# Root of the norms applied to a projection's products at their eviction, squares added on VectorE, and transposed layouts

**Trace summary.** The page is one execution under the profiler, slowest core; times in us unless marked ns, Lnnn a source line. Parts: engine busy times, 40 slices in busy tenths (PEclk is TensorE's granted clock), DMA queues, the critical chain, the costliest instruction groups (busy, mean ns, idle before and its releaser), DMA issues.

```text
span 1957.8 us, 30244 instructions
## 1 busy us (share of the span) xinstructions
PE 1794.5 (92%) x12894; PEld 1672.9 (85%) x12894; DVE 537.5 (27%) x861; ACT 495.9 (25%) x901; POOL 266.9 (14%) x337
## 2 busy tenths in 40 slices
PE   5979998999999997999999867999999999999378
PEld 5957887999999996897789666999999999999277
DVE  2332434432232326353333420101011011010262
ACT  4322443322122214343343400101001001010242
POOL 5732202000000003044220211000000000000210
PEclk8989999999999998999999857999999999999589
DMA  3354421222222312314542215686776876864312
GB/s 130 101 148 84 96 86 43 80 92 96 85 90 93 99 59 67 97 55 99 77 101 76 108 44 190 225 287 211 244 254 216 272 224 216 295 200 144 129 41 84
DMA packets 71701, 261.34 MB, mean 133 GB/s; under 512 B 10088, under 2 KB 12640, under 8 KB 71568
## 3 DMA queue, kind: packets, MB, share of 16 engines
q1 hardware_dynamic: 57632, 219.24, 34.8%
q0 software_dynamic: 13952, 40.38, 7.9%
HBM read 237.85 MB, written 21.96 MB: 133 GB/s over the span
## 4 chain that ended last, share of the span: by engine, by line
PE 82%; issue 5%; DVE 4%; ACT 3%; POOL 2%; DMA 2%; POOLq 2%; ACTq 0%; DVEq 0%
PE lin L640 70%; PE aux L640 9%; DVE zreg L1377 2%; DVE h_lo L1374 1%; DMA yrow<-yslot,idxu 1%; PE aux L901 1%; PE aux L893 1%; DVE x L1374 0%; PE aux L892 0%; POOLq L511 0%; POOL xslot L532 0%; PE lin L1007 0%; ACT zreg L1058 0%; PE aux L902 0%; ACT zreg L1060 0%
## 5 line engine op out<-in xcount | busy, mean ns | idle before, releaser
L640 PE MATMUL lin<-h_hi,whi 128*128 128x260 f32 x1664 | 444.9, 288 | 15.1 <-DVE h_lo L1374 14.0
L640 PE MATMUL lin<-h_lo,whi 128*128 128x260 f32 x1664 | 437.6, 285 | 0.0
L640 PEld LDWEIGHTS lin<-h_hi,whi 128*128 128x128 f32 x1664 | 317.9, 191 | 26.8 <-issue 20.5
L640 PE MATMUL lin<-h_hi,wlo 128*128 128x260 f32 x1664 | 337.9, 285 | 0.0
L640 PE MATMUL lin<-zreg,wreg 128*128 128x160 f32 x2304 | 321.2, 301 | 2.3 <-issue 1.6
L640 PEld LDWEIGHTS lin<-zreg,wreg 128*128 128x128 f32 x2304 | 316.8, 191 | 4.3 <-issue 4.2
L640 PEld LDWEIGHTS lin<-h_lo,whi 128*128 128x128 f32 x1664 | 317.6, 191 | 0.0
L640 PEld LDWEIGHTS lin<-h_hi,wlo 128*128 128x128 f32 x1664 | 259.2, 191 | 0.0
L1374 DVE TENSOR_TENSOR wlo<-wreg,whi 128x1024 fp32r<-128x1024 f32 (+2 forms) x152 | 186.5, 1230 | 150.2 <-ACT whi L1014 149.9
L1014 ACT ACTIVATE whi<-wreg 128x1024 fp32r<-128x1024 f32 (+2 forms) x152 | 154.9, 1020 | 92.4 <-DMA wreg<-in_ple_w_gate 38.9
L640 PE MATMUL lin<-gs,wreg 128*128 128x160 f32 x1056 | 151.9, 300 | 0.0
(11 more groups left out here) (283 smaller groups left out, 2294.4 us busy)
## 6 DMA issues: line engine op xcount, KB each, us to landing
wreg<-in_moe_w_gate SPq DMA_DIRECT2D x72, 512.0 KB, 4.3
wreg<-in_moe_w_up SPq DMA_DIRECT2D x72, 512.0 KB, 4.4
wreg<-in_moe_w_down SPq DMA_DIRECT2D x48, 704.0 KB, 5.6
wreg<-in_w_in_slabs SPq DMA_DIRECT2D x44, 512.0 KB, 3.6
wreg<-in_ffn_w_gate SPq DMA_DIRECT2D x22, 512.0 KB, 3.5
wreg<-in_ffn_w_up SPq DMA_DIRECT2D x22, 512.0 KB, 3.5
wreg<-in_ffn_w_down SPq DMA_DIRECT2D x16, 704.0 KB, 4.1
ring_more<-in_moe_w_down SPq DMA_DIRECT2D x16, 704.0 KB, 5.5
```

The source lines that it names most:

```text
L640: return nc.tensor.matmul(out, lhsT, rhs, start=start, stop=stop)
```

**Timings so far.**

- median of 3 runs: 1961.11 us
- the profiled execution: 1959.67 us, span 1957.8 us, granted clock 0.944
- TensorE matmul busy: 1794.5 us (92%)
- VectorE, ScalarE, POOL busy: 537.5, 495.9, 266.9 us
- DMA: 261.34 MB, 133 GB/s over the span

**Reference program.**

```python
def _rms_norm(x, w):
    return x * lax.rsqrt(jnp.mean(x * x, axis=-1, keepdims=True) + RMS_EPS) * w
# per layer i
h = _rms_norm(x, W['norm_mix_pre'][i])
mix = concat([pool(h), mlstm(h), gmlp(h)]) @ W['w_out'][i]      # all three start from h @ W['w_in'][i]
x = x + _rms_norm(mix, W['norm_mix_post'][i])
h = _rms_norm(x, W['norm_ffn_pre'][i])
f = swiglu(h) if i == 0 else moe(h)        # silu(h@wg)*(h@wu) @ wd; layer 1: top 2 of 8 experts
x = x + _rms_norm(f, W['norm_ffn_post'][i])
gate = sigmoid(_rms_norm(x, W['norm_ple'][i]) @ W['ple_w_gate'][i])
x = x + gate * (p[i] @ W['ple_w_proj'][i])
```

**Change tried.** Three parts. (1) At the inputs of win, of gate/up in layer 0 and of PLE, h becomes `x * w` without the root: ScalarE writes the high part with the norm's weight as its scale, VectorE the low part in one operation; the means of that norm stand between the chunks of the first slab, and `rn` is multiplied in by VectorE as it evicts a slab. Exp, Silu and Sigmoid run from SBUF behind that. The gates are computed after slab 0, multiplied by `rn` on VectorE. (2) Squares are added up on VectorE, leaving two chunks' worth of mean matmuls, for the norm behind wout in both layers, the norm behind the last down pass, and the norm between PLE of layer 0 and win of layer 1. The mixture of experts keeps its norm as it was. (3) x, p and the norm weights are passed transposed, y leaves transposed, chunk by chunk; the zeroing of the token buffer is issued after the loop over the heads, and a semaphore takes the place of the drain in that loop. PLE's loop is unrolled.

```diff
 # gpsimd
+            pool.dma_start(cols[:, :], A["columns"]).then_inc(c_in, 16)      # for eight loads of rows
-                if L == 0:
-                    for n in range(NSLOT // P):                  # ahead of the loop over the heads
-                        pool.dma_start(xflat[:, n]..., zeros).then_inc(x_zero, 16)
...
-                        if i == 3:
-                            pool.drain()
+                        if i == 3:
+                            pool.wait_ge(e_mask, hn + 1)
...
+                if L == 0:                                       # behind the loop, ahead of the load of p
+                    pool.memset(ytb[:, :, :], 0.0)
+                    pool.drain()
+                    for n in range(NSLOT // P):
+                        pool.dma_start(xflat[:, n]..., zeros).then_inc(x_zero, 16)
 # tensor
+            def mean_of_sum(N):
+                pe.wait_ge(sq_used, N * DC + DC - 1)
+                for a in range(2):
+                    mm(aux[:, a, 0:HALF], bcol(C_MEAN), two(sq_sum)[:, a], True, False)
+                pe.wait_ge(sq_ready, N * DC + DC)
+                for a in range(2):
+                    last = mm(aux[:, a, 0:HALF], bcol(C_MEAN), two(sq[:, (DC - 1) % 4])[:, a], False, True)
+                last.then_inc(sq_used, 1)
+            def new_h(N, means=None):
+                def ready(k):
+                    pe.wait_ge(h_ready, DC * N + k + 1)
+                    if means is not None and k:
+                        mean(means, k - 1)
+                return ready
-                norm(5 * L)
-                ...                                              # the gates' matmuls
                 for n in range(2 * WIN_P):
-                    slab(q, q % 2, n % 2, DC, h_hi, h_lo)
+                    slab(q, q % 2, n % 2, DC, h_hi, h_lo, None, new_h(3 * L, None if L else 0) if n == 0 else None)
+                    if n == 0:
+                        mean_of_sum(5 * L) if L else mean(0, DC - 1)
+                        gates_of()
                     mixers(L, n)
 # scalar
+            def new_h(N, w, ready, means=None):
+                for c in range(DC):
+                    ready(c)
+                    cp(h_hi[:, c], x[:, c], scale=cols[:, w + c:w + c + 1]).then_inc(h_hi_ok, 1)
+                    if means is not None:
+                        square(means, c, two(x[:, c]))
-                        cp(two(z[:, n]), lin[:, 2 * s:2 * s + 2, 0:HALF]).then_inc(pair_free[s], 1)
...
+                        act.wait_ge(pair_free[0], q + 1)         # gate/up; PLE alike with Sigmoid
+                        nc.scalar.activation(sg, sg, ACT.Silu).then_inc(sg_ok, 1)
 # vector
+            def add_squares(N, c):
+                if 1 <= c < DC - 1:
+                    dve.wait_ge(sq_ready, N * DC + c + 1)
+                    if c == 1:
+                        tt(sq_sum, sq[:, 0], sq[:, 1], ALU.add).then_inc(sq_used, 2)
+                    else:
+                        dve.wait_ge(sq_used, N * DC + c)
+                        tt(sq_sum, sq_sum, sq[:, c % 4], ALU.add).then_inc(sq_used, 1)
+            def low_h(N, w, c):
+                dve.wait_ge(h_hi_ok, N * DC + c + 1)
+                stt(h_lo[:, c], x[:, c], cols[:, w + c:w + c + 1], h_hi[:, c].bitcast(f32), ALU.mult, ALU.subtract).then_inc(h_ready, 1)
+                # in normed, two chunks behind its products: low_h(*h, c - 2)
+                if n == 0:                                       # mixers: the gates
+                    dve.wait_ge(gates, L + 1)
+                    tt(two(rows[:, R_IG]), aux[0:H, 2:4, 0:HALF], two(rn[0:H]), ALU.mult)
+                    tt(two(rows[:, R_F]), aux[32:32 + H, 2:4, 0:HALF], two(rn[32:32 + H]), ALU.mult).then_inc(gates_in, 1)
                     split(q + 1, (q + 1) % 2, s, DC)             # win
+                    dve.wait_ge(pe_slab, q * 2 + (s + 1))
+                    dve.wait_ge(r_ready, 1 + 5 * L)
+                    tt(two(z[:, n]), lin[:, 2 * s:2 * s + 2, 0:HALF], two(rn), ALU.mult).then_inc(pair_free[s], 1)
                     mixers(L, n)
+                                tt(two(sg), lin[:, 0:2, 0:HALF], two(rn), ALU.mult).then_inc(pair_free[0], 1)  # gate/up, PLE
                             tt(two(gt), two(sg), lin[:, 2:4, 0:HALF], ALU.mult).then_inc(pair_free[1], 1)
                             dve.drain()
+                            tt(gt, gt, rn, ALU.mult).then_inc(gt_ok, 1)                                        # gate/up
 # end, on sync
+            for c in range(DC):
+                sp.wait_ge(ple_x, DC * (DEPTH - 1) + c + 1)
+                sp.dma_start(O["y_t"][:, c, :], x[:, c]).then_inc(y_st, 16)
```

More of the change, by code:

```diff
@@ L107, in build @@
         ht = z[:, 12:14]
-        rn = z[:, 14]
+        rn = z[:, 22]
         sg = z[:, 15]
@@ L640, in mm @@
                 return nc.tensor.matmul(out, lhsT, rhs, start=start, stop=stop)
[L642 to L653, removed]
+            pe.wait_ge(c_in, 32)
             def mean(N, c):
@@ L808, in _ @@
             for L in range(DEPTH):
-                norm(5 * L)
[L811 to L815, removed]
-                        o = aux[:, 2 + a, 0:HALF]
-                        mm(o, gwh[:, gk], two(h_hi[:, k])[:, a], k == 0, False)
-                        mm(o, gwh[:, gk], two(h_lo[:, k])[:, a], False, False)
-                        last = mm(o, gwl[:, gk], two(h_hi[:, k])[:, a], False, k == DC - 1)
@@ L820, in _, with gates_of @@
-                last.then_inc(gates, 1)
+                def gates_of():
+                    pe.wait_ge(gw_lo, L + 1)
+                    for k in range(DC):
+                        gk = slice(k * GW, k * GW + P)
+                        for a in range(2):
+                            o = aux[:, 2 + a, 0:HALF]
+                            mm(o, gwh[:, gk], two(h_hi[:, k])[:, a], k == 0, False)
+                            mm(o, gwh[:, gk], two(h_lo[:, k])[:, a], False, False)
+                            last = mm(o, gwl[:, gk], two(h_hi[:, k])[:, a], False, k == DC - 1)
+                    last.then_inc(gates, 1)
@@ L1020, in split, with stream @@
                 cp(whi[:, slot, 0:kc * P], wst[:, slot, 0:kc * P]).then_inc(hi_done, 1)
-            def stream(base, pairs, kc, after, take, table=None, par=None):
+            def stream(base, pairs, kc, after, take, table=None, par=None, flat=False):
                 if table == ACT.Ln:
@@ L1384, in split, with stream @@
                    ALU.subtract).then_inc(lo_done, 1)
-            def stream(base, pairs, kc, after, take, par=None):
+            def stream(base, pairs, kc, after, take, par=None, flat=False):
                 par = base % 2 if par is None else par
@@ L1415, in make_h, with normed @@
                     dve.wait_ge(h_hi_ok, N * DC + c + 1)
-                    dve.wait_ge(ht_ready, N * DC + c + 1)
+                    dve.wait_ge(ht_ready, c + 1)
                     tt(h_lo[:, c], ht[:, c % 2], h_hi[:, c].bitcast(f32), ALU.subtract).then_inc(h_ready, 1)
-            def normed(N, w):
-                for c in range(DC + 1):
+            def normed(N, w, h=None):
+                for c in range(DC + 2):
+                    if h is not None and c >= 2:
+                        low_h(*h, c - 2)
                     if c < DC:
@@ L1548, in _ @@
                 split(0, 0, s, DC)
-            dve.wait_ge(cols_ok, 1)
-            dve.wait_ge(x_ok, DC + 1)
+            dve.wait_ge(c_in, 32)
+            for n in range(4):
+                dve.wait_ge(x_in[n], 16)
             for L in range(DEPTH):
```

289 lines of the change are left out of this document (133 added, 156 removed).

**Estimate beforehand.** TensorE, busy 92% of the span, was taken as the bound, with gains in its gaps and slow clock. The terms summed to -74.85 from 1959.67, giving 1884.8, or 1886 on the median; range 1862 to 1916, its own range 1872 to 1900.

**Outcome.** The kernel now needs 2.6% less time.

The changed kernel takes 1910.39 us (median of four runs, 1909.18 to 1911.69) where the kernel before took 1962.3 beside it: a ratio of 0.9736 (95% interval 0.972 to 0.9753), or 51.9 us less. The forecast was 1886 with a range of 1862 to 1916. The direction and the stated range held; the gain is two thirds of the 74.85 us that the sum promised.

| step | forecast | measured | from, before -> after |
|---|---|---|---|
| start, to slab 1 of layer 0 | -14.0 | -10.9 | 51.55 -> 40.66 |
| win of layer 0, slab 1 to wout | -14.2 | -11.0 | 212.3 -> 201.4 |
| win of layer 1, slab 1 to wout | +6.8 | +10.3 | 191.5 -> 201.8 |
| wout, both layers | -13.0 | -12.9 | 56.0 + 57.4 -> 50.3 + 50.4 |
| wout to gate/up, first slab | -7.7 | -7.4 | 30.0 -> 22.6 |

What follows compares the result with a forecast made beforehand.

Steps and rivals of the forecast that it cites:

- wout: In wout, squares summed on VectorE take six means and p's transposes off TensorE: 6.5 us in each layer, -13.0.
- the transition to gate/up: Layer 0, wout's last mean to gate/up's first slab: second root off the path, 22.3 us against 30.0, -7.65.
- PLE to win: From PLE of layer 0 to win's second slab in layer 1: 19.5 us instead of 31.16, -11.6.
- the end: After the last slab: product, drain, add and one store take 4.1 us instead of 16.48, -12.4.
- The first rival: Interleaved first slabs, each waiting for rounded chunks, run at half clock: +44 us, so 1930; chance 0.13.
- The second rival: The moved zero-fill delays p at wout: up to the old wait of 14.2 us, 1900; chance 0.12.
- the third: Win's evictions queue behind VectorE's mixer waits and stall TensorE: at 1.8 us each slab, 1965; chance 0.06.
- The fourth: Better overlap: head 0's chain shifts with the slabs, VectorE isn't held by POOL's adds: -12 and -12, 1862; chance 0.07.
- Start: Layer 0's start: transposed input and earlier gate weights bring slab 1 to 37.5 from 51.55, -14.0.
- win: In win, moved zero-fill and replaced drain give -20.9 in layer 0; head 0 waiting for later gates costs +6.0 per layer.
- gate/up and down: Rest of gate/up, and down: -3.2, with -4.7 from squares summed on VectorE in the last down pass, less eviction tails.
- PLE: In PLE, -2.8 per layer: first pair -5.75, six later pairs +2.95 for the split queued behind the eviction.

Runs made afterwards that it cites:

- Both runs on PLE: Changed kernel with VectorE's weight split ahead of the eviction from PLE's second pair on, 1898.5 us; then also the first pair's split ahead of the root, 1888.39 us.
- the control: The changed kernel itself, unaltered, run again on the chip of two later runs: 1908.78 us, ratio 0.9718.
- the run with PLE's first pair mended: Changed kernel with PLE's split ahead of the eviction, and ScalarE splitting the second pair's gate slab ahead of the root: 1888.39 us, ratio 0.9626.

**Why the prediction was right, and where it was wrong.**

The direction was right, and for the reason given: the gaps at the transitions shrank, and VectorE's new work stayed hidden in win, though not in PLE. That 1910 lies in the stated range is in part luck. The forecast's own range ended at 1900; the range to 1916 was there for rivals 1 and 2, which did not come about, and what filled it were other costs, listed below.

**Right, with its size:** wout, the transition to gate/up, PLE to win, the end. These are chains of few operations whose rows stood in the trace of before: the transition's pair took 4.33 us (4.68 forecast), the end 4.04 (4.1). The six means and the transposes of p add up to 6.4 in each layer rather than the 6.5 of the sum.

**The first rival**, interleaved slabs at half clock, did not come about. In the stretch behind wout the first two chunks ran slow (the first matmuls of the first took 0.42 us each, those of the third 0.28), the last ones at full level, 0.72 and 0.88 us of matmuls and means a chunk (chain of waits, changed kernel), with pauses of 0.9 us after every second chunk. Its price had been added up wrongly, too: 8.5, three times 8.5, 10 and 8 are 52, so 1938 and not 1930.

```profile
311.69 0.72 PE lin L626 x6
312.41 0.88 PE aux L626 x4
313.29 0.72 PE lin L626 x6
```

The section of the Trainium skill that I had set beside it ("TensorE: Matmul & The Clock Gate", section "HAM oscillation — how this bites in real kernels") describes longer waits between the bursts; I had stretched it to these pauses, and there it did not apply. For the waits of 3.0 to 4.7 us in one piece (head 0, ahead of down, ahead of wout) the traces agree with it: 0.68 to 0.89 behind them. That standing still does it is shown by the runs with matmuls of no use for the waits ahead of down and of wout.

**The second rival** (zeroing comes back at wout) and **the third** (evictions queue behind the mixers): no wait for p, none for an eviction inside win. The load of p was issued at 247.18 and took 17.8 us to land, behind the zeroing; ScalarE rounds p at 274.21, 9 us later. **The fourth** (head 0's chain shifts with the slabs) did not come either: head 0 waited in both layers.

**Start, 3.1 short.** The failed step is "land 3.4 us later". The gates' weights landed 6.64 us after their issue, beside x and four slabs of weights. The 3.4 of the earlier trace rows is the median of all four such loads of the run, and that of the two at the start alone was 3.0: they were issued at 12.33 and 13.30 then, and at 8.30 and 9.24 now, while in both traces the large loads keep some 400 GB/s moving until about 13. That these hold the small ones up is read off the times; no run tries it by itself. First rounding at 17.74, not 14.8:

```profile
9.24 6.64 DMA gwf<-in_w_in
15.89 0.02 issue
15.91 0.52 ACT gwh L991
16.43 0.02 issue
16.45 1.28 ACT L1034
17.73 0.01 issue
17.74 0.74 ACT h_hi L991
```

**win, 3.2 and 3.5 short.** The mechanism was right: the gates' chain holds head 0, and the run with the gates first took the wait away. The sizes were off. The chain was to grow by 0.6 and grew by 1.7. The prediction had the gates' matmuls of layer 1 end at 843.38; but the 1.81 of the earlier trace rows is how long ScalarE had stood idle, and the matmuls ended at 845.15, 48.4 us ahead of the end of the masked product at 893.53. After the change it is 50.1, from 808.05 to 858.12 (timelines: last matmul of the gates before and after, product after):

```profile
844.87 0.28 PE L640 MATMUL aux<-h_hi,gwl 128*128 128x260 f32 x1
```

```profile
807.77 0.28 PE L626 MATMUL aux<-h_hi,gwl 128*128 128x260 f32 x1
...
857.43 0.69 DVE L1353 SCALAR_TENSOR_TENSOR region_y<-aux,region_y 128x512 f32<-128x512 f32 x1 [11.18 <-POOL region_y L536]
```

Of the 1.7 the products by the root and the bias operations are 0.7, and most of the rest is one subtraction on POOL, 2.21 us instead of 1.28 (spans on POOL are rough). With it, 2.7-5.7-1.7 = -4.7 is the wait that layer 1 shows; layer 0, with 49.6, waits 4.2. Behind the waits came slower clock: head 0's 24 matmuls took 9.5 and 8.1 us where those of head 1 take 6.4, so 3.1 in layer 0 and 1.7 in layer 1. Then there were long slabs, one and two of 1.5, where I took 2.2 for all that follows the wait. The long slabs do not belong to the wait: the run with the gates first has two of them in layer 0.

**gate/up and down, 4.1 short.** Two terms were missing. POOL's clearing of the accumulator waits for the second root of that norm, and VectorE waits for the clearing ahead of its first eviction: 1.5 us, for a wait that I did not follow through POOL's queue. And behind the first wait ahead of down the clock now falls as well, 1.5 us, where before only the second was followed by 0.89. With the 1.5 of the tails, 0.9-1.5-1.5-1.5 = -3.6 is left for the means and their sum, of -4.7 forecast; where the last 1.1 went stays open.

**PLE, 11.4 short, the largest.** "Slab 0 of pair 1 waits for the mean 0.9, root 1.47, eviction 0.61, split 1.23" listed VectorE's queue and left out ScalarE's: its own split of that slab stands behind the root too, with a table load of 1.28 and a warm-up of 0.20 between. The slab started 5.2 us behind the last mean, and from there to the next gate slab were 9.5 us (10.2 in layer 1) instead of 7.18, for the clock was slow behind the wait. The queueing behind the eviction was forecast as +0.49 a pair; the wait was 0.47, but a slab behind a wait takes 6.01 to 6.04 in the chain of waits instead of 5.72, so the pair was 7.94 instead of 7.18: +0.76. Both runs on PLE gave these back.

**What to carry to other kernels.**

When a result that many wait for (here the root) moves later against its consumers, write down the queue of every engine behind it, not only of the one that uses it: the costs that were missed were a weight split, a table load and a clearing that merely stood behind the root. Count a wait of TensorE as its length plus what the clock loses behind it (1.5 to 3 us here, behind waits of 2.2 to 4.7; one wait of 2.2 cost nothing), and matmuls of no use in the wait as a way to keep that. And where an eviction goes to an engine that also prepares the next operand, prepare first, if the eviction has slack.

**What was not expected of the hardware.**

In win single slabs take 7.34 to 7.5 us instead of 5.7 to 6.0, at a clock of 0.77 (the slab at 108.99 of the control), although TensorE waits for nothing and the work ahead of them is the same. There are none to three of them in a layer, and not the same ones in every execution of one kernel, but the places recur: in layer 0 of the changed kernel it is one in the first profile, and the control has another two and that one too; in layer 1 both have the same two. The kernel before has one in layer 0, the run with PLE's first pair mended none at all. They come behind a head's transposes and small matmuls, which in other executions leave the clock at full. What picks the places was not tried, and stays open.
